# Experts' outputs returned to their rows by one single-precision one-hot product in place of three bfloat16 ones

## The chip, the cores and the metric

The kernel runs on one core of one Trainium2 chip. The metric is the device time of the whole program in microseconds (us), the median of several runs. TensorE is PE in the views (PEld is its weight load), VectorE is DVE, ScalarE is ACT, GpSimd is POOL, and SyncE, which issues most DMAs here, is SP.

## The reference, cut to what matters

Two layers of a decoder trunk on 512 positions of width 1024, all in float32. A layer is a token mixer (a recurrent block in layer 0, sparse attention in layer 1, each beside a small cross-attention) followed by a mixture of 32 gated-MLP experts, of which each position takes two. Only the mixture is touched by the change:

```python
gate = p_g * v2 / jnp.sum(v2, axis=-1, keepdims=True)
eid = (g_sel * EXPERTS_PER_GROUP + e_sel).reshape(-1).astype(jnp.int32)
y = grouped_swiglu(xt, eid, w_gate, w_up, w_down).reshape(N, TOP_K_IN_GROUP, D)
out = jnp.sum(y * gate[..., None].astype(y.dtype), axis=1)
...
# one expert: (silu(xb @ w_gate[e]) * (xb @ w_up[e])) @ w_down[e], 1024 -> 512 -> 1024
```

Every expert's rows are multiplied by that expert's three matrices, weighted, and added back to the rows of x that they came from.

## The kernel before, in words

The experts are worked off in pairs, 16 pairs in each layer. A pair is two experts with 64 slots each, so that 128 gathered rows fill the 128 partitions. For each pair six blocks of weights of 2 MB (two each of gate, up and down) are loaded by SP into a ring of nine buffers ("units", `NU = 9`). SP issues a load as soon as TensorE has read the unit that it overwrites: `pair_weights` waits on `gate_psum`, `up_psum` or `y_psum` of earlier pairs.

TensorE's order for pair n, in `pair` of its block, is written out by hand:

1. wait for the two gate blocks, then the gate product (`both`, L1390): eight k-steps for each expert, each expert on 64 of the array's columns;
2. the way back of pair n-1 for row tiles 0 and 1 (`combine_of`, `combine`, L1412);
3. wait for the two up blocks, then the up product (L1390 again);
4. the way back of pair n-1 for row tiles 2 and 3;
5. transposes of the hidden values (`hidden_T`, L1396) and of the gathered rows of pair n+1 (`tokens_T`, L1383);
6. wait for the two down blocks, then the down product (`down`, L1404), in two halves c of 512 columns.

The way back is a product with a one-hot matrix: `onehot` has for each of the 128 slots of the pair a row of 512 with a one at the position that the slot belongs to. For each of the four tiles t of 128 positions, and each half c, the outputs y of the pair are multiplied by `onehot[:, t*128:(t+1)*128]`; VectorE adds the result in PSUM to x (`add_tile`, L1949). Both operands of that product are bfloat16. So that y keeps its precision it is split into three bfloat16 parts, high, middle and low, and there are three products for each t and c that accumulate in one bank:

- ScalarE copies the half of y out of PSUM as bfloat16 (`y_hi`, L1032), VectorE subtracts that from PSUM (`y_rest`, float32, L1942), ScalarE rounds the rest (`y_mi`, L1035), VectorE subtracts again (`y_lo`, L1945);
- the semaphores `y_high`, `y_rest`, `y_mid` and `y_low` order these four steps, and TensorE waits for `y_mid` and `y_low` before it starts on tile 0.

VectorE's order for a pair is: copy the pair's slots (`cur`), add tiles 0 and 1 of pair n-1, the gated product (`hidden`, L1932), add tiles 2 and 3, copy out the transposed rows (`tokens_out`, L1926), write `onehot` (L1936), then its part of the split.

The last pair of a layer has no next pair to hide in. ScalarE and VectorE then split half 0 fully before half 1 (`split_by_half`, L1041 and L1043; `last_split`, L1980 and L1984), TensorE does all four tiles of half 0 as soon as the down product is issued and then all four of half 1 (L1478), each into a bank of its own, and VectorE adds half rows (L1992). In layer 0 the rows' norm of layer 1 follows (`row_norm`, L787), in layer 1 the four output stores (L618).

There is also a path for experts with over 64 rows; the trace shows none of its products (L1390 has 2,048 records, 32 pairs of 64).

## Time and profile before

| | |
|---|---|
| median of 3 runs | 1542.25 us (1539.33 to 1542.98) |
| profiled execution, its own time | 1538.88 us |
| its span, first to last instruction | 1537.0 us |
| mean granted TensorE clock | 0.964 of full speed |
| TensorE busy, VectorE, ScalarE | 1408.1, 599.1, 330.6 us |
| experts of layer 0, first gate product to end of last down product | 294.75 to 755.07 us |
| experts of layer 1, the same | 1064.02 to 1523.93 us |
| one-hot products (L1412) in the trace | 157.5 us busy, 660 records |

Times in the views are in us from the start of the span. A float32 product of two operands shows as two MATMUL records, a bfloat16 product as one; a few records are missing. "Busy" is the time that at least one instruction of the group covers; a record's own length is longer than its share, since matmuls overlap.

### The profile page before, as it was taken

Reading aid. Unit: us, or ns where it says so; the run is one execution under the profiler, and the core shown is the slowest. Engines: PE = TensorE matmul, PEld = TensorE weight load, DVE = VectorE, ACT = ScalarE, POOL = GpSimd, SP = SyncE. Lnnn points to the kernel's source line nnn. Section 1 sums busy time; section 2 is a strip of 40 time slices with the busy share of each in tenths; the row PEclk is TensorE's granted clock in tenths of the full one; section 3 lists DMA queues with packets and bytes.
Section 4 is the critical chain, followed back from the end, with each engine's and each line's share of the span. In section 5 each row is a group of like instructions: output and inputs, shape, how many; then the busy total and the mean of one; then the engine's idle time right before and its main releaser. Section 6 shows DMA issues by size and latency. Waiting matters only on the chain.

```text
span 1537.0 us, 16494 instructions
## 1 busy us (share of the span) xinstructions
PE 1408.1 (92%) x6169; PEld 624.4 (41%) x6233; DVE 599.1 (39%) x1102; ACT 330.6 (22%) x620; POOL 103.0 (7%) x199
## 2 busy tenths in 40 slices
PE   5999899599999989999999989995999999999987
PEld 4444645333333333333454545453333333333333
DVE  2554212333333332333539865123333333333333
ACT  3265311011011110111226755110111111111110
POOL 1000100200000000000000123002000000000000
PEclk9999999699999999999999989995999999999999
DMA  8700163599999999999820110545999999999995
GB/s 314 246 0 0 55 270 140 191 425 426 427 425 428 427 427 427 428 428 427 339 71 0 47 68 1 222 161 185 411 427 427 427 427 427 427 427 428 427 427 212
DMA packets 56250, 457.37 MB, mean 298 GB/s; under 512 B 15468, under 2 KB 20124, under 8 KB 31240
## 3 DMA queue, kind: packets, MB, share of 16 engines
q1 hardware_dynamic: 49108, 447.81, 70.4%
q0 software_dynamic: 5504, 8.68, 1.6%
q8 instruction: 33, 0.54, 0.1%
q10 hardware_dynamic: 1588, 0.20, 0.1%
q14 instruction: 17, 0.14, 0.0%
HBM read 459.50 MB, written 10.53 MB: 306 GB/s over the span
## 4 chain that ended last, share of the span: by engine, by line
PE 70%; DMA 21%; DVE 4%; ACT 2%; issue 1%; ACTq 1%; POOL 0%; DVEq 0%; SPq 0%; POOLq 0%
PE ps L1086 22%; PE ps L1390 21%; DMA arena<-in_moe_w_gate 14%; PE ps L1404 10%; DMA arena<-in_moe_w_up 6%; PE ps L1412 6%; PE ps L1336 2%; PE ps L1383 2%; PE ps L1095 1%; PE ps L1275 1%; PE ps L1316 1%; PE ps L1396 1%; PE ps L1149 1%; DMA mix<-scratch_xn,idx 0%; PE ps L1373 0%
## 5 line engine op out<-in xcount | busy, mean ns | idle before, releaser
L1390 PE MATMUL ps<-arena,xT 128*64 128x512 f32 x2048 | 462.2, 605 | 32.3 <-DMA arena<-in_moe_w_gate 25.6
L1390 PEld LDWEIGHTS ps<-arena,xT 128*64 128x64 f32 x2048 | 149.9, 139 | 328.3 <-issue 324.9
L1949 DVE TENSOR_TENSOR x<-ps,x 128x1024 f32<-128x1024 f32 x120 | 146.5, 1224 | 223.2 <-PE ps L1412 220.8
L1404 PE MATMUL ps<-arena,xT 128*64 128x512 f32 x1024 | 226.8, 595 | 0.0
L1086 PE MATMUL ps<-xT,arena 128*128 128x512 f32 x384 | 167.6, 594 | 1.1 <-issue 1.1
L1412 PE MATMUL ps<-mix,xT 128*128 128x512 bf16 x660 | 157.5, 380 | 6.4 <-issue 4.8
L1404 PEld LDWEIGHTS ps<-arena,xT 128*64 128x64 f32 x1024 | 70.7, 137 | 131.7 <-issue 127.9
L1086 PE MATMUL ps<-arena,mix 128*128 128x512 f32 x256 | 112.7, 600 | 2.8 <-DMA arena<-in_w_out 2.1
L1412 PEld LDWEIGHTS ps<-mix,xT 128*128 128x128 bf16 x720 | 65.5, 98 | 119.5 <-issue 48.7
L1086 PEld LDWEIGHTS ps<-xT,arena 128*128 128x128 f32 x384 | 72.4, 190 | 93.0 <-issue 92.1
L1932 DVE SCALAR_TENSOR_TENSOR xT<-ps,cur,xT 128x512 f32<-128x512 f32 x32 | 24.0, 751 | 210.4 <-PE ps L1390 210.4
L1942 DVE TENSOR_TENSOR mix<-ps,mix 128x512 f32<-128x512 f32 x60 | 41.5, 691 | 158.5 <-ACT mix L1032 158.5
L1026 ACT ACTIVATE xT<-ps 128x512 f32<-128x512 f32 x32 | 19.1, 597 | 388.2 <-PE ps L1396 388.2
L1032 ACT ACTIVATE mix<-ps 128x512 bf16<-128x512 f32 x60 | 35.8, 597 | 201.9 <-PE ps L1404 201.9
L1086 PEld LDWEIGHTS ps<-arena,mix 128*128 128x128 f32 x256 | 48.8, 192 | 62.7 <-issue 60.4
L692 POOL CAST idx<-tabP 128x1 int32 (+1 forms) x34 | 6.2, 184 | 969.1 <-PE ps L1383 778.9
L1022 ACT ACTIVATE xT<-ps 128x512 f32<-128x512 f32 x32 | 19.1, 597 | 233.6 <-PE ps L1390 233.6
L685 POOL TENSOR_SCALAR arena<-arena,small 128x256 f32<-128x256 f32 (+3 forms) x80 | 39.4, 510 | 294.1 <-DVE small L1672 227.3
L1926 DVE TENSOR_TENSOR xT<-ps,gains 128x512 f32<-128x512 f32 x68 | 43.8, 686 | 13.5 <-PE ps L1383 9.2
L1383 PE MATMUL ps<-ident,mix 128*128 128x128 f32 x272 | 37.8, 284 | 11.0 <-DMA mix<-scratch_xn,idx 11.0
L1802 DVE TENSOR_TENSOR x<-ps,x 128x512 f32<-128x512 f32 x16 | 11.1, 691 | 88.4 <-PE ps L1086 88.4
L1945 DVE TENSOR_TENSOR mix<-mix 128x512 bf16<-128x512 f32 x60 | 41.2, 687 | 2.9
(253 smaller groups left out, 1163.3 us busy)
## 6 DMA issues: line engine op xcount, KB each, us to landing
arena<-in_moe_w_gate SPq DMA_DIRECT2D x64, 2048.0 KB, 29.8
arena<-in_moe_w_up SPq DMA_DIRECT2D x64, 2048.0 KB, 30.8
arena<-in_moe_w_down SPq DMA_DIRECT2D x64, 2048.0 KB, 31.5
arena<-in_lru_w_in SPq DMA_DIRECT2D x2, 3072.0 KB, 16.4
arena<-in_dsa_w_in SPq DMA_DIRECT2D x1, 5120.0 KB, 16.0
arena<-in_w_mem_kv SPq DMA_DIRECT2D x2, 2048.0 KB, 9.0
scratch_xn<-arena SPq DMA_DIRECT2D x8, 512.0 KB, 8.0
arena<-in_w_out SPq DMA_DIRECT2D x1, 4096.0 KB, 13.2
```

The lines of the kernel that those rows point to most:

```text
L685: ins = pool.tensor_scalar(buf[:, h, 0:width], buf[:, h, 0:width], inv[:, h:h + 1], 1.0, ALU.mult, ALU.mult)
L1032: act.activation(y_hi[part, c, :], ps[part, BANK_Y + c, :], ACT.Copy).then_inc(q["y_high"], 1)
L1086: ins = pe.matmul(b[part, cols], l, r, start=i == 0, stop=i == len(pairs) - 1)
L1336: ins = pe.matmul(b, v_sb[:, s, :], PT_sb[:, m_ % 2, s, :], start=s == 0, stop=s == qb)
L1383: ins = pe.transpose(ps[:, BANK_XT[k // 4], (k % 4) * P:(k % 4) * P + n], xg[0:n, k::KD][:, 0:P], ident[0:n, 0:n])
L1390: ins = pe.matmul(ps[e * CAP:(e + 1) * CAP, bank, :], tokT[:, k, e * CAP:(e + 1) * CAP], rows_in[u][:, k, :], start=k == 0, stop=k == KD - 1)
L1404: ins = pe.matmul(ps[e * CAP:(e + 1) * CAP, BANK_Y + c, :], hT[:, j, e * CAP:(e + 1) * CAP], rows_down[u][:, j, c * 512:(c + 1) * 512], st ...
L1412: ins = pe.matmul(ps[:, 4 + 2 * (t % 2) + c, :], onehot[part, t * P:(t + 1) * P], y[part, c, :], start=q == 0, stop=q == 2)
L1926: dve.tensor_tensor(tokT[:, 4 * q:4 * q + 4, :], ps[:, BANK_XT[q], :].rearrange("p (k n) -> p k n", k=4), gains[:, 3 * L + 2, 4 * q:4 * q ...
L1942: dve.tensor_tensor(y_rest[part, c, :], ps[part, BANK_Y + c, :], y_hi[part, c, :], ALU.subtract).then_inc(q["y_rest"], 1)
L1945: dve.tensor_tensor(y_lo[part, c, :], y_rest[part, c, :], y_mi[part, c, :], ALU.subtract).then_inc(q["y_low"], 1)
L1949: dve.tensor_tensor(x[:, t, :], ps[:, b:b + 2, :].rearrange("p a n -> p (a n)"), x[:, t, :], ALU.add).then_inc(s_, 1)
```

## The change

The three bfloat16 parts go. ScalarE copies each half of y once, as float32, into `y_sb`; `onehot` becomes float32 and moves from the xT area into the mix area that the parts leave free; each one-hot product is one float32 product. VectorE's two subtractions, ScalarE's second rounding and their semaphores go, in the loop, in the last pair and in the path for full experts. The special orders for the last pair shrink to the copies and the adds (`last_adds`). VectorE gains one wait at the head of `pair`, for its own `onehot` of the pair before (`g_done`), ahead of the copy to `cur`.

```diff
@@ -366,15 +366,13 @@
 
 
 
-        onehot = flatT[:, 1024:1280].bitcast(BF16)
         silu = flatT[:, 1280:1792]
         h_sb = flatT[:, 1792:2304]
         hT = flatT[:, 2304:2816].rearrange("p (j n) -> p j n", j=KF)
         flatM = mix[:, :, :].rearrange("p a b -> p (a b)")
         xg = flatM[:, 0:D]
-        y_rest = flatM[:, 1024:2048].rearrange("p (c n) -> p c n", c=2)
-        y_parts = [flatM[:, 2048 + 512 * q:2560 + 512 * q].bitcast(BF16).rearrange("p (c n) -> p c n", c=2) for q in range(3)]
-        y_hi, y_mi, y_lo = y_parts
+        y_sb = flatM[:, 1024:2048].rearrange("p (c n) -> p c n", c=2)
+        onehot = flatM[:, 2048:2560]
         HALF = [slice(0, CAP), slice(CAP, P)]
         route_area = flatT[:, 2816:4096]
 
@@ -431,8 +429,7 @@
         landed = [sem(f"landed{u}") for u in range(NU)]
         gathered = sem("gathered")
         idx_ready, cur_ready = sem("idx_ready"), sem("cur_ready")
-        names = ["xt_psum", "xt_sbuf", "gate_psum", "up_psum", "silu_done", "h_done", "ht_psum", "ht_sbuf", "y_psum", "y_high", "y_rest",
-                 "y_mid", "y_low",
+        names = ["xt_psum", "xt_sbuf", "gate_psum", "up_psum", "silu_done", "h_done", "ht_psum", "ht_sbuf", "y_psum", "y_sbuf",
                  "g_done", "c_psum", "c_added"]
         m = {n: sem(n) for n in names}
         ov = [{n: sem(f"ov{L}_{n}") for n in names + ["landed", "cur", "idx", "gathered"]} for L in range(2)]
@@ -1025,34 +1022,22 @@
                     act.wait_ge(q["ht_psum"], n + 1)
                     act.activation(hT, ps[:, BANK_HT, :].rearrange("p (j n) -> p j n", j=KF), ACT.Copy).then_inc(q["ht_sbuf"], 1)
 
-                def split(q, n, part=slice(0, P)):
+                def outputs(q, n, part=slice(0, P)):
 
                     for c in range(2):
                         act.wait_ge(q["y_psum"], n * 2 + (1 + c))
-                        act.activation(y_hi[part, c, :], ps[part, BANK_Y + c, :], ACT.Copy).then_inc(q["y_high"], 1)
-                    for c in range(2):
-                        act.wait_ge(q["y_rest"], n * 2 + (1 + c))
-                        act.activation(y_mi[part, c, :], y_rest[part, c, :], ACT.Copy).then_inc(q["y_mid"], 1)
-
-                def split_by_half(q, n):
-
-                    for c in range(2):
-                        act.wait_ge(q["y_psum"], n * 2 + (1 + c))
-                        act.activation(y_hi[:, c, :], ps[:, BANK_Y + c, :], ACT.Copy).then_inc(q["y_high"], 1)
-                        act.wait_ge(q["y_rest"], n * 2 + (1 + c))
-                        act.activation(y_mi[:, c, :], y_rest[:, c, :], ACT.Copy).then_inc(q["y_mid"], 1)
-
-                def pair(n, first=False, last=False):
+                        act.activation(y_sb[part, c, :], ps[part, BANK_Y + c, :], ACT.Copy).then_inc(q["y_sbuf"], 1)
+
+                def pair(n, first=False):
                     silu_of(m, n)
                     hidden_out(m, n)
                     if not first:
                         act.wait_ge(m["c_psum"], n * NT)
-                    (split_by_half if last else split)(m, n)
+                    outputs(m, n)
 
                 pair(NP * L, first=L == 0)
-                with act.Fori(1, NP - 1) as i:
+                with act.Fori(1, NP) as i:
                     pair(i + NP * L)
-                pair(NP * L + NP - 1, last=True)
                 o = ov[L]
                 act.wait_ge(ld["ovl"], 16 * (L + 1))
                 n_ov = act.value_load(ov_n[0:1, 0:1], min_val=0, max_val=OVMAX)
@@ -1061,7 +1046,7 @@
                     with act.Fori(0, n_ov) as i:
                         silu_of(o, i, slice(0, CAP))
                         hidden_out(o, i)
-                        split(o, i, slice(0, CAP))
+                        outputs(o, i, slice(0, CAP))
                     act.wait_ge(ov_added[L], 1)
 
 
@@ -1408,17 +1393,15 @@
                 def combine(t, s_, part=slice(0, P)):
 
                     for c in range(2):
-                        for q, y in enumerate(y_parts):
-                            ins = pe.matmul(ps[:, 4 + 2 * (t % 2) + c, :], onehot[part, t * P:(t + 1) * P], y[part, c, :],
-                                            start=q == 0, stop=q == 2)
+                        ins = pe.matmul(ps[:, 4 + 2 * (t % 2) + c, :], onehot[part, t * P:(t + 1) * P], y_sb[part, c, :],
+                                        start=True, stop=True)
                     ins.then_inc(s_, 1)
 
                 def combine_of(n, ts, started=True):
 
                     for t in ts:
                         if t == 0:
-                            pe.wait_ge(m["y_mid"], n * 2 + 2)
-                            pe.wait_ge(m["y_low"], n * 2 + 2)
+                            pe.wait_ge(m["y_sbuf"], n * 2 + 2)
                             pe.wait_ge(m["g_done"], n + 1)
                         if started or t >= 2:
                             pe.wait_ge(m["c_added"], n * NT + (t - 1))
@@ -1471,12 +1454,10 @@
                 pe.wait_ge(m["xt_sbuf"], 2 * (NP + 1) * (L + 1))
                 pe.wait_ge(m["g_done"], last + 1)
                 for c in range(2):
-                    pe.wait_ge(m["y_mid"], last * 2 + (1 + c))
-                    pe.wait_ge(m["y_low"], last * 2 + (1 + c))
+                    pe.wait_ge(m["y_sbuf"], last * 2 + (1 + c))
                     for t in range(NT):
-                        for q, y in enumerate(y_parts):
-                            ins = pe.matmul(ps[:, last_bank(t, c), :], onehot[:, t * P:(t + 1) * P], y[:, c, :],
-                                            start=q == 0, stop=q == 2)
+                        ins = pe.matmul(ps[:, last_bank(t, c), :], onehot[:, t * P:(t + 1) * P], y_sb[:, c, :],
+                                        start=True, stop=True)
                         ins.then_inc((half_psum, m["c_psum"])[c], 1)
 
                 o = ov[L]
@@ -1497,8 +1478,7 @@
                         hidden_T(o["ht_psum"], CAP)
                         pe.wait_ge(o["ht_sbuf"], i + 1)
                         down((2,), o["y_psum"])
-                        pe.wait_ge(o["y_mid"], i * 2 + 2)
-                        pe.wait_ge(o["y_low"], i * 2 + 2)
+                        pe.wait_ge(o["y_sbuf"], i * 2 + 2)
                         pe.wait_ge(o["g_done"], i + 1)
                         for t in range(NT):
                             if t >= 2:
@@ -1935,15 +1915,6 @@
                 def one_hot(c, s_, part=slice(0, P)):
                     dve.tensor_scalar(onehot[part, :], iota_tok[part, :], c[part, 0:1], None, ALU.is_equal).then_inc(s_, 1)
 
-                def split(q, n, part=slice(0, P)):
-
-                    for c in range(2):
-                        dve.wait_ge(q["y_high"], n * 2 + (1 + c))
-                        dve.tensor_tensor(y_rest[part, c, :], ps[part, BANK_Y + c, :], y_hi[part, c, :], ALU.subtract).then_inc(q["y_rest"], 1)
-                    for c in range(2):
-                        dve.wait_ge(q["y_mid"], n * 2 + (1 + c))
-                        dve.tensor_tensor(y_lo[part, c, :], y_rest[part, c, :], y_mi[part, c, :], ALU.subtract).then_inc(q["y_low"], 1)
-
                 def add_tile(t, s_):
                     b = 4 + 2 * (t % 2)
                     dve.tensor_tensor(x[:, t, :], ps[:, b:b + 2, :].rearrange("p a n -> p (a n)"), x[:, t, :], ALU.add).then_inc(s_, 1)
@@ -1956,6 +1927,8 @@
                         add_tile(t, m["c_added"])
 
                 def pair(n, p, first=False, second=False, last=False):
+                    if L or not first:
+                        dve.wait_ge(m["g_done"], n)
                     dve.tensor_copy(cur[:], tabP[:, p, :] if isinstance(p, int) else
                                     tabP[:, bass.ds(p, 1), :].rearrange("p a b -> p (a b)")).then_inc(cur_ready, 1)
                     if not first:
@@ -1969,19 +1942,9 @@
                     tokens_out(m["xt_psum"], n + (L + 2), m["xt_sbuf"])
                     one_hot(cur[:], m["g_done"])
                     if last:
-                        last_split(n)
-                    else:
-                        split(m, n)
-
-                def last_split(n):
-
-                    def rest(c):
-                        dve.wait_ge(m["y_high"], n * 2 + (1 + c))
-                        dve.tensor_tensor(y_rest[:, c, :], ps[:, BANK_Y + c, :], y_hi[:, c, :], ALU.subtract).then_inc(m["y_rest"], 1)
-
-                    def low(c):
-                        dve.wait_ge(m["y_mid"], n * 2 + (1 + c))
-                        dve.tensor_tensor(y_lo[:, c, :], y_rest[:, c, :], y_mi[:, c, :], ALU.subtract).then_inc(m["y_low"], 1)
+                        last_adds(n)
+
+                def last_adds(n):
 
                     def add(t, c):
                         if c == 0:
@@ -1992,12 +1955,7 @@
                         dve.tensor_tensor(xh, ps[:, last_bank(t, c), :], xh, ALU.add).then_inc((half_added, m["c_added"])[c], 1)
 
                     dve.wait_ge(m["c_added"], n * NT)
-                    rest(0)
-                    low(0)
-                    rest(1)
-                    add(0, 0)
-                    low(1)
-                    for t in range(1, NT):
+                    for t in range(NT):
                         add(t, 0)
                     for t in range(NT):
                         add(t, 1)
@@ -2025,7 +1983,6 @@
                         dve.wait_ge(o["up_psum"], i + 1)
                         dve.wait_ge(o["silu_done"], i + 1)
                         hidden(ov_cur[:, :], o["h_done"], slice(0, CAP))
-                        split(o, i, slice(0, CAP))
                         for t in range(NT):
                             dve.wait_ge(o["c_psum"], i * NT + (t + 1))
                             add_tile(t, o["c_added"])
```

## Rows read from the trace of the kernel before

**Rows 1.** The page: busy time by engine; GB/s moved in 40 equal slices.

```profile
PE 1408.1 (92%) x6169; PEld 624.4 (41%) x6233; DVE 599.1 (39%) x1102; ACT 330.6 (22%) x620; POOL 103.0 (7%) x199
...
GB/s 314 246 0 0 55 270 140 191 425 426 427 425 428 427 427 427 428 428 427 339 71 0 47 68 1 222 161 185 411 427 427 427 427 427 427 427 428 427 427 212
```

**Rows 2.** Gate-to-gate windows: us; busy PE, PEld, DVE, ACT, POOL; PEclk, DMA, GB/s.

```profile
320.02:347.68 27.66, 27.45 (x133) 10.43 (x132) 10.08 (x13) 3.54 (x6) 1.21 (x2) 1.00 1.01 428
...
514.42:544.78 30.36, 27.75 (x131) 10.85 (x133) 11.45 (x16) 4.72 (x9) 1.18 (x2) 1.00 1.01 428
...
666.48:697.00 30.52, 29.41 (x132) 10.88 (x134) 8.93 (x12) 2.69 (x5) 1.19 (x2) 0.94 1.00 427
...
727.14:755.07 27.93, 27.70 (x130) 10.89 (x134) 9.91 (x13) 2.91 (x5) 0.00 (x0) 1.00 0.88 361
```

**Rows 3.** Waits of PE, layer 0: total us, times, longest.

```profile
PE ps L1390 <- DMA arena<-in_moe_w_gate: 11.8, 7, 2.2
```

**Rows 4.** Timeline of pair 1, layer 0: start, us, engine, line.

```profile
320.02 7.04 PE L1390 MATMUL ps<-arena,xT 128*64 128x512 f32 x32
...
321.48 1.47 DVE L1945 TENSOR_TENSOR mix<-mix 128x512 bf16<-128x512 f32 x2
...
327.21 2.54 PE L1412 MATMUL ps<-mix,xT 128*128 128x512 bf16 x11 [0.16 <-issue]
...
329.68 7.09 PE L1390 MATMUL ps<-arena,xT 128*64 128x512 f32 x32
336.70 2.76 PE L1412 MATMUL ps<-mix,xT 128*128 128x512 bf16 x11
...
339.30 0.63 PE L1396 MATMUL ps<-ident,xT 128*128 128x128 f32 x4
...
342.07 0.48 DVE L1936 TENSOR_SCALAR xT<-iota_tok,cur 128x512 bf16<-128x512 f32 x1
```

**Rows 5.** Groups by line and shape: busy us, mean ns, idle before.

```profile
L1412 PE MATMUL ps<-mix,xT 128*128 128x512 bf16 x660 | 157.5, 380 | 6.4 <-issue 4.8
L1086 PE MATMUL ps<-arena,mix 128*128 128x512 f32 x256 | 112.7, 600 | 2.8 <-DMA arena<-in_w_out 2.1 <-DVE mix L1784 0.7
L1412 PEld LDWEIGHTS ps<-mix,xT 128*128 128x128 bf16 x720 | 65.5, 98 | 119.5 <-issue 48.7
L1086 PEld LDWEIGHTS ps<-arena,mix 128*128 128x128 f32 x256 | 48.8, 192 | 62.7 <-issue 60.4 <-DMA arena<-in_w_out 2.3
...
L1942 DVE TENSOR_TENSOR mix<-ps,mix 128x512 f32<-128x512 f32 x60 | 41.5, 691 | 158.5 <-ACT mix L1032 158.5
```

**Rows 6.** Timeline of PE in a float32 stream of layer 1.

```profile
970.48 27.70 PE L1086 MATMUL ps<-arena,mix 128*128 128x512 f32 x64 [0.72 <-DVE mix L1784]
998.02 1.04 PE L1095 MATMUL ps<-ident,arena 128*128 128x128 f32 x8
```

**Rows 7.** Timeline behind the last down product of layer 0.

```profile
747.96 7.09 PE L1404 MATMUL ps<-arena,xT 128*64 128x512 f32 x32
...
755.10 0.60 ACT L1041 ACTIVATE mix<-ps 128x512 bf16<-128x512 f32 x1 [1.32 <-PE ps L1404]
755.21 2.54 PE L1478 MATMUL ps<-mix,xT 128*128 128x512 bf16 x11 [0.16 <-issue]
...
757.72 4.27 DVE L1992 TENSOR_TENSOR x<-ps,x 128x512 f32<-128x512 f32 x7
...
760.28 1.06 ACT L787 ACTIVATE arena<-x 128x1024 f32<-128x1024 f32 x1 [1.39 <-DVE x L1992]
```

**Rows 8.** Timeline of layer 1: second gate, last gate, last down, last adds.

```profile
1090.35 7.04 PE L1390 MATMUL ps<-arena,xT 128*64 128x512 f32 x32
...
1496.05 4.51 PE L1390 MATMUL ps<-arena,xT 128*64 128x512 f32 x20 [1.65 <-DMA arena<-in_moe_w_gate]
...
1516.84 7.09 PE L1404 MATMUL ps<-arena,xT 128*64 128x512 f32 x32
...
1526.60 4.27 DVE L1992 TENSOR_TENSOR x<-ps,x 128x512 f32<-128x512 f32 x7
```

## Prediction

> **What bounds the kernel now.** I read the page first. TensorE is busy for 92% of the span, but the row of GB/s also stands at 425 to 428 through both stretches of experts [rows 1], so two candidates lie nearly level there, and shares cannot tell them apart. So I cut layer 0's experts into windows from one gate product to the next [rows 2]. Pairs 1 to 6 each take 27.66 us (one of six alike stands), with TensorE busy for 27.45 of it: TensorE sets the pace. Pair 7 is the turn. From pair 8 on a window takes 30.4 us (727.14 − 514.42 = 212.7 over 7 pairs), while TensorE's work is no more than it was: now the weights set the pace. The waits say the same: the gate product waits for its blocks 7 times, at most 2.2 us each [rows 3]. The reader is to see a race: the stretch starts with nine units loaded; TensorE, at 27.66 a pair, eats that lead against a DMA that needs 30.4, and it is gone after seven pairs. Layer 1 ends in such a wait too [rows 8].
>
> So time added on TensorE costs its full size in the early pairs, and in the later ones only what exceeds the cover of the DMA. The question is what one way back costs before and after.
>
> **The price of the product, before.** In the timeline of pair 1 [rows 4] the first half of the way back goes from 327.21 to the up product at 329.68, 2.47 us, and the second from 336.70 to the transposes at 339.30, 2.60 us. Sum 5.07 us for 24 bfloat16 matmuls (4 tiles, 2 halves, 3 parts), 0.211 us each.
>
> **After.** There are 8 float32 products of 128x128 by 128x512. None stands at that line, but the output projection has the same shape: L1086 out of arena and mix shows 256 records [rows 5] where the program has 4 tiles by 2 halves by 8 steps by 2 layers = 128 products. So a float32 product is two records. One uninterrupted stretch of 64 records runs from 970.48 until the next line starts at 998.02 [rows 6]: 27.54 / 64 = 0.430 us a record, 0.861 a product, 4.1 times a bfloat16 one. Then the new way back is 8 × 0.861 = 6.88 us, against 5.07: **1.81 us more a pair**. Three cheap products are replaced by one that costs over four.
>
> Here the Trainium skill can be read either way. Its page "Perfetto Trace Analysis", section "Engine Utilization", puts the mode FP32_LOW_HIGH at half the array's rate; a product would then cost 0.42 us, the way back 3.4 us, and the change would save 1.7 us a pair. "FP8 and Floating Point Precision", section "TensorE Precision Notes", counts four passes for true FP32, so 6.75 us by the bfloat16 row. The count of records sides with the second.
>
> Bounds of the 1.81: the lowest takes the old groups by their own length (2.54 + 2.76 less the 0.1 that a record overlaps the next, 5.20), so 1.68. The highest takes 7.04 us for the 32 records of the gate product [rows 4], which also are 16 slots of two passes each, so 7.04 − 5.07 = 1.97; the 0.16 us that the first load leaves idle [rows 4] grows by the longer load, 192 against 98 ns [rows 5], by 0.09 at up to two places: 2.15 in all. I take 1.81, from the row of the same shape.
>
> **The removed split.** VectorE loses four instructions and ScalarE two in each pair, but the split of pair 0 ends at 322.95 (321.48 + 1.47) and its product starts at 327.21 [rows 4]: 4.3 us early, behind the gate product. VectorE is busy 10.1 of 27.66 us [rows 2]. Removing hidden work gives nothing inside the loop. The new ScalarE copy has the old one's shape and lies behind the same gate product. The one-hot writes float32 where it wrote bfloat16, 0.48 us at 342.07 [rows 4]; even doubled it ends long before 354.8 (327.21 + 27.66), when it is needed. The new wait on `g_done` is for VectorE's own earlier instruction; behind it stand the copy to `cur` and the adds, which wait for TensorE anyway. All of these cost nothing as long as the 7 us gate product covers them.
>
> **What TensorE's pace becomes.** 27.66 + 1.81 = 29.47 us a pair, just below the DMA's 30.4. So TensorE eats the lead by 0.9 a pair and not by 2.7, and never reaches its end. Pair 1's gate starts at 320.02; at 29.47 the last pair's gate (pair 15) starts at 320.02 + 14 × 29.47 = 732.6, against 727.14 when its blocks let it start before. TensorE would be 5.5 us behind the weights, and its waits are gone. The last down product ends at 320.02 + 15 × 29.47 = 762.1, against 755.05 (747.96 + 7.09 [rows 7]): **+7.0 us**. In layer 1: 1090.35 + 442.05 = 1532.4 against 1523.9 (1516.84 + 7.09 [rows 8]): **+8.5 us**. The gain of the vanished waits is already inside these numbers. So is the granted clock: pairs 1 to 6 have 1.00, the 2.4 GHz level, and 0.94 shows only where a wait stood before the pair [rows 2].
>
> **The ends of the layers.** Here the split was not hidden: half 1's copy starts at 755.10, the last add ends at 757.72 + 4.27 = 761.99 [rows 7], 6.9 us behind the down product. After the change the copy of half 0 is done under the down product, that of half 1 under half 0's products, and TensorE runs 8 float32 products without a break: 0.16 + 6.88 = 7.04, and one add of about 0.8 with its start follows: 7.85. So the saved split is eaten by the dearer products: +0.9 us. In layer 0 the next layer begins with ScalarE's squares of row tile 0, at 760.28, 5.2 behind the down product [rows 7]; then five of the eight products and an add are needed, 0.16 + 4.3 + 0.8 = 5.3. So layer 1 starts 7.0 + 0.1 = 7.1 later. In layer 1 the stores follow the last adds: 8.5 + 0.9 = 9.4, less some 0.5 by which the last store had waited for the three before it (an estimate: four issues took 2.9 us): 8.9.
>
> **Sum.** 7.1 + 8.9 = 16.0 us. On the profiled execution, 1538.88 (span 1537.0 and 1.9 around it), that is 1554.9. The median of the runs is 3.4 higher; with it, 1558.3. The runs differ by 3.6 us with a DMA that sets the pace in half of the pairs; if TensorE sets it in all, part of that goes. I forecast **1557**, about 1.0% slower. About 0.3% (4.6 us) is what a measurement here can tell from no change.
>
> **Rivals.**
>
> *The DMA covers it.* If the way back costs less than computed, the last gate product still waits for its weights. That decides at a period of (727.14 − 320.02) / 14 = 29.08 us in layer 0 and (1496.05 − 1090.35) / 14 = 28.98 in layer 1 [rows 8], a way back of 6.4 us, 0.40 a record. Then only the last pair's 1.4 and a tail of about +0.7 are paid, 2 us a layer: 1542.25 + 4 = 1546. For it: the margin is only 0.4 us a pair. Against it: 0.430 is taken from 64 records. I give 0.10.
>
> *Faster: one record a product.* Should the one-hot product run as one record of 0.43 us, the way back is 3.44, 1.6 less. The loop's end stays with the DMA; the last pair gains 1.6, and the tail falls from 6.9 to about 4.5 (copy 0.6, four products 1.7 behind half 0's, add 0.8, and starts), 4 us a layer: 1534. It decides below 5.07 us for the way back. For it: nothing in the rows. Against it: every float32 product counted shows two records. 0.04. This is the case that the page with half rate would give.
>
> *Weight loads come out of cover.* If each of the 16 loads of 192 ns stood ahead of its record, the way back would be 16 × 0.622 = 9.95, a pair 32.5 us, and 15 pairs in two layers about 30 × 3.07 = 92 us more than the forecast: 1649. It would need TensorE's loads not to overlap; in the 64-record stretch 64 loads of 192 ns would add 12.3 us to 27.5 and do not [rows 5, 6]. 0.02. "TensorE: Matmul & The Clock Gate", section "The mechanism", says that loads overlap running matmuls only when the row group differs; here it does not differ, and the trace shows the overlap all the same.
>
> *The slower TensorE starves the DMA.* Units come free up to 1.8 us later in each pair. If the DMA then idles over 5.5 us in the first pairs, waits return at the end, some 3 us a layer more: 1563. Against it: from 307 us on the GB/s row is flat [rows 1], and loads are queued ahead. 0.08.
>
> **The numbers.** Forecast 0.76, the rivals 0.10, 0.04, 0.02 and 0.08. Within the forecast the bounds of the way back, 1.68 to 2.15, give 15 × (−0.13 to +0.34) = −2 to +5 us a layer, so 12 to 26 us in all, 1551 on the profiled execution to 1568 on the median; its upper end needs both costly assumptions at once. I set the range at 1549 to 1565, which leaves out most of the first rival, all of the second and third. Faster by over 0.3%: 0.04. Within: half of the first rival and a little of the forecast's low edge, 0.07. Slower: 0.89.
>
> **What would show it.** Right: at the changed line some 512 float32 records of 0.43 us (256 products); gate-to-gate windows of 29.3 to 29.6 us in pairs 1 to 14 alike; the gate product's waits on its blocks near zero; GB/s a little below 427; the last adds about 7.8 us behind the last down product. Wrong: waits on the gate blocks still at 2 us in the late pairs (first rival), about 256 records (second), idle time of over 1 us ahead of each one-hot product (third). The prediction is wrong above all if the period is not 27.66 + 1.8.

## The result

The changed kernel takes 1553.69 us (median of 4 runs, 1552.87 to 1555.98), the kernel before 1540.88 beside it (4 runs, 1539.33 to 1542.98): 1.0085 times as long, 95% interval 1.0066 to 1.0103. That is 12.8 us, or 0.85%, slower. The forecast was 1557, with a range of 1549 to 1565. The profiled executions differ by 14.0 us (spans 1537.0 and 1551.0), and the reading below goes by them. A second, larger comparison of the same two kernels (among the experiments) gave 1553.64 and 1540.96.

The page of the changed kernel, the span and the GB/s in 40 slices, against [rows 1]:

```profile
span 1551.0 us, 15815 instructions
...
GB/s 316 239 0 0 55 288 133 204 422 427 427 427 425 427 429 426 428 426 428 245 92 1 61 53 1 244 144 207 424 426 429 426 426 428 428 428 426 428 427 123
```

The rate of the loads stays at its old level, 422 to 429 GB/s inside the two stretches of experts, so the longer way back does not make the DMA idle. In both kernels the weights of layer 0 have arrived by 745 us (210 GB/s from 740 to 745 before, 246 after), while TensorE's last down product now ends 8 us later: it has more of its stretch without loads beside it, and the last slices fall from 339 to 245 and from 212 to 123.

The groups of the changed line and of its neighbours (mean ns of one record, idle time before them):

```profile
L1375 PE MATMUL ps<-arena,xT 128*64 128x512 f32 x2048 | 454.9, 597 | 3.1 <-DVE xT L1906 3.1
...
L1396 PE MATMUL ps<-mix 128*128 128x512 f32 x480 | 222.0, 605 | 0.0
...
L1396 PEld LDWEIGHTS ps<-mix 128*128 128x128 f32 x480 | 86.2, 189 | 134.8 <-issue 134.8
```

480 records are 30 pairs by 8 products by two. They cover 222.0 us, where the bfloat16 ones covered 157.5 [rows 5]. The gate and up products (L1375, before L1390) no longer wait for any DMA; what is left, 3.1 us, is the first gate of each layer. The 11.8 us of [rows 3] are gone.

Windows from one gate product to the next, the first and the last pair of layer 0 with a whole way back in them (columns as in [rows 2]):

```profile
320.18:349.70 29.52, 29.52 (x126) 11.12 (x124) 7.71 (x9) 2.39 (x4) 1.21 (x2) 1.00 1.01 421
733.55:763.18 29.63, 29.63 (x127) 10.98 (x123) 7.33 (x8) 2.39 (x4) 0.00 (x0) 1.00 0.88 348
```

TensorE is busy in every microsecond of both; the clock is at its upper level, 2.4 GHz (granted 1.00), throughout. The timeline of pair 1, against [rows 4]:

```profile
320.18 7.04 PE L1375 MATMUL ps<-arena,xT 128*64 128x512 f32 x32
327.14 3.70 PE L1396 MATMUL ps<-mix 128*128 128x512 f32 x8
330.78 7.09 PE L1375 MATMUL ps<-arena,xT 128*64 128x512 f32 x32
337.79 3.70 PE L1396 MATMUL ps<-mix 128*128 128x512 f32 x8
341.33 0.63 PE L1381 MATMUL ps<-ident,xT 128*128 128x128 f32 x4
```

From start to next start a half of the way back takes 3.64 and 3.54 us, where it took 2.47 and 2.60: 2.11 us more. From the start of the gate product to the first half it is 6.96 us, where it was 7.19: the 0.16 us of idle time there are gone, and the records overlap a little. Over 14 pairs the period is (733.55 − 320.18) / 14 = 29.53 us, and 29.53 − 27.66 = 1.87 us a pair, forecast 1.81.

The end of layer 0, against [rows 7]:

```profile
756.16 7.09 PE L1389 MATMUL ps<-arena,xT 128*64 128x512 f32 x32
...
763.18 7.13 PE L1459 MATMUL ps<-mix 128*128 128x512 f32 x16
...
768.55 1.06 ACT L784 ACTIVATE arena<-x 128x1024 f32<-128x1024 f32 x1 [2.68 <-DVE x L1955]
...
770.35 0.69 DVE L1955 TENSOR_TENSOR x<-ps,x 128x512 f32<-128x512 f32 x1 [0.17 <-PE ps L1459]
```

The float32 products run on behind the last down product without a break, and the last add ends 771.04 − 763.18 = 7.86 us behind it, where it was 6.92.

Where the time came from, as offsets of the changed profile against the one before:

| | before | after | offset | forecast |
|---|---|---|---|---|
| layer 0: pair 1's gate | 320.02 | 320.18 | +0.2 | 0 |
| end of the last down product | 755.05 | 763.18 | +8.1 | +7.0 |
| last add | 761.99 | 771.04 | +9.05 | +7.9 |
| layer 1: pair 1's gate | 1090.35 | 1095.63 | +5.3 | +7.1 |
| end of the last down product | 1523.93 | 1538.64 | +14.7 | +15.6 |
| end of the span | 1537.0 | 1551.0 | +14.0 | +16.0 |

After the change the end of a down product is taken as the start of the next product, which the last record overlaps by 0.07 us. The two loops cost 8.0 and 9.4 us, and between the last add of layer 0 and pair 1 of layer 1, where the change edits nothing, 3.8 us come back.

### The profile page after: what moved, and what is told of

The parts are those of the page before. It is cut to its first block, busy times and chain, and to the rows that moved or that the text cites. A ratio compares the mean times of both kernels' runs of the same rounds, so it can differ in the third digit from the quotient of the medians.

```text
span 1551.0 us, 15815 instructions
## 1 busy us (share of the span) xinstructions
PE 1462.2 (94%) x5977; PEld 642.2 (41%) x5977; DVE 523.0 (34%) x974; ACT 293.8 (19%) x556; POOL 103.0 (7%) x199
## 4 chain that ended last, share of the span: by engine, by line
PE 92%; DVE 3%; ACT 2%; issue 1%; DMA 1%; ACTq 1%; POOL 0%; DVEq 0%; POOLq 0%
PE ps L1375 29%; PE ps L1071 22%; PE ps L1389 14%; PE ps L1396 14%; PE ps L1368 2%; PE ps L1321 2%; PE ps L1080 1%; PE ps L1381 1%; PE ps L1260 1%; PE ps L1301 1%; PE ps L1459 1%; DMA mix<-scratch_xn,idx 0%; PE ps L1358 0%; PE ps L1191 0%; PE ps L1215 0%
## 5 line engine op out<-in xcount | busy, mean ns | idle before, releaser
L1375 PE MATMUL ps<-arena,xT 128*64 128x512 f32 x2048 | 454.9, 597 | 3.1 <-DVE xT L1906 3.1
L1375 PEld LDWEIGHTS ps<-arena,xT 128*64 128x64 f32 x2048 | 145.9, 138 | 302.4 <-issue 302.4
L1389 PE MATMUL ps<-arena,xT 128*64 128x512 f32 x1024 | 226.8, 595 | 0.0
L1396 PE MATMUL ps<-mix 128*128 128x512 f32 x480 | 222.0, 605 | 0.0
L1396 PEld LDWEIGHTS ps<-mix 128*128 128x128 f32 x480 | 86.2, 189 | 134.8 <-issue 134.8
L1389 PEld LDWEIGHTS ps<-arena,xT 128*64 128x64 f32 x1024 | 70.7, 137 | 131.8 <-issue 127.9
L1029 ACT ACTIVATE mix<-ps 128x512 f32<-128x512 f32 x64 | 38.2, 597 | 215.3 <-PE ps L1389 215.3
L1368 PEld LDWEIGHTS ps<-ident,mix 128*128 128x128 f32 x272 | 34.7, 196 | 11.2 <-issue 11.2
L1071 PE MATMUL ps<-arena 128*128 128x256 f32 (+4 forms) x156 | 35.8, 413 | 2.5 <-DVE arena L1519 2.5
```

The source lines that it names most:

```text
L1029: act.activation(y_sb[part, c, :], ps[part, BANK_Y + c, :], ACT.Copy).then_inc(q["y_sbuf"], 1)
L1071: ins = pe.matmul(b[part, cols], l, r, start=i == 0, stop=i == len(pairs) - 1)
L1368: ins = pe.transpose(ps[:, BANK_XT[k // 4], (k % 4) * P:(k % 4) * P + n], xg[0:n, k::KD][:, 0:P], ident[0:n, 0:n])
L1375: ins = pe.matmul(ps[e * CAP:(e + 1) * CAP, bank, :], tokT[:, k, e * CAP:(e + 1) * CAP], rows_in[u][:, k, :], start=k == 0, stop=k == KD - 1)
L1389: ins = pe.matmul(ps[e * CAP:(e + 1) * CAP, BANK_Y + c, :], hT[:, j, e * CAP:(e + 1) * CAP], rows_down[u][:, j, c * 512:(c + 1) * 512], st ...
L1396: ins = pe.matmul(ps[:, 4 + 2 * (t % 2) + c, :], onehot[part, t * P:(t + 1) * P], y_sb[part, c, :], start=True, stop=True)
```

## The experiments

The theory: TensorE's longer way back sets the pace of all pairs, and before, the weights had covered that pace in the late pairs. So of 30 pairs by 1.87 = 56 us of added TensorE work only some 17 are felt in the two loops, because the DMA's pace had already cost the rest. Rivals: the loss comes from the layers' ends or from contention; every microsecond of TensorE counts; the removed split had been worth something.

**Lighter loads.** If the weights were the cover, the cover can be taken away: half of each down block is not loaded, in both kernels.

```diff
-sp.dma_start(rows_down[u], src.rearrange("a (p j) n -> p (a j) n", j=KF)).then_inc(done, 16)
+sp.dma_start(rows_down[u][:, :, 0:512], src.rearrange("a (p j) n -> p (a j) n", j=KF)[:, :, 0:512]).then_inc(done, 16)
```

The kernel before:

> The kernel before, with only half of each down block loaded (1 MB of 2 MB; the other half of the buffer holds old data, so the result is not the reference's). A pair's weights then need about 25 us in place of 30.4, less than TensorE's 27.66. If TensorE's work is felt in full wherever the weights don't cover it, all pairs after the first take 27.66 us: the last down product of layer 0 ends near 735 (755 before), layer 1's stretch shortens by a like 19, in all about 1502 us. Rival, that the weights do not set the pace in the late pairs: no change, 1541.

Measured: 1502.26 us (1500.04 to 1504.84; ratio to the kernel before 0.9753, 0.9734 to 0.9772). A window of a late pair, from one down product to the next:

```profile
701.54:729.20 27.66, 27.66 (x134) 10.43 (x133) 10.08 (x13) 3.54 (x6) 1.18 (x2) 1.00 0.65 245
```

The changed kernel:

> The changed kernel with the same halved load of the down blocks (result not the reference's). TensorE already sets the pace in all pairs at 29.5 us, so nothing is to be gained: 1554 us, windows of 29.5 us. The difference to the kernel before with the same lighter load is then 30 pairs by 1.86 us minus little, some 52 us, where it was 13 with the full load. Rival, that the changed kernel's loss comes from the ends of the layers or from a contention with the loads: the difference stays near 13, or falls with the load.

Measured: 1553.68 us (1552.84 to 1553.98; ratio 1.0082, 1.0065 to 1.0099). A late pair:

```profile
696.85:726.37 29.52, 29.52 (x125) 11.12 (x124) 7.66 (x9) 2.39 (x4) 1.19 (x2) 1.00 0.91 364
```

Both came out as expected. The lighter load saves 38 us in the kernel before and nothing in the changed one, and the price of the change rises from 13 to 51.4 us, near the full 56. In the loops it is the full 56: from pair 1's gate to the end of the last down product each layer with the lighter load takes 415.0 us in the kernel before and 443.0 in the changed one, 28.0 = 15 × 1.87. So the price is TensorE's, and the DMA's pace had hidden most of it. Contention with the loads is out: a lighter load would have made the changed kernel faster.

**One product fewer.** The changed kernel with seven of the eight products in each way back inside the loop.

```diff
                     for c in range(2):
+                        if c == 1 and t in (3,):
+                            continue
                         ins = pe.matmul(ps[:, 4 + 2 * (t % 2) + c, :], onehot[part, t * P:(t + 1) * P], y_sb[part, c, :],
```

> The changed kernel, which leaves out one of the eight float32 products of each way back inside the loop (tile 3, half 1), so that the result is not the reference's. A way back is then 6.1 us and a pair of TensorE's work 28.65, below the 29.08 at which the weights take over again. Theory: waits on the gate blocks return in the last pairs, the last pair's gate starts near 727 and not 721, and the time is the one of before plus about 1 us for the last pair and 0.9 for the end in each layer: 1545 us. Rival, that every microsecond taken off TensorE is gained: 1554 minus 30 times 0.88, 1527.

Measured: 1540.05 us (10 runs; ratio 0.9999, 0.9989 to 1.0009). That is 5 us under the theory's 1545 and 13 over the rival's 1527. The last gate product of layer 0 does stand where the weights let it, with the one wait on them that returned:

```profile
727.58 7.09 PE L1375 MATMUL ps<-arena,xT 128*64 128x512 f32 x32 [1.12 <-DMA arena<-in_moe_w_gate]
```

In layer 1 no such wait returned, and this trace shows why: the pair's period is 29.0 us (1090.65 to 1496.73 in 14), not 28.65. With one product fewer a wait comes out that the product had covered. From the waits of TensorE's own weight load (PEld) in layer 0 (us in total, times, longest), the transposes of the next rows behind VectorE's add of tile 2:

```profile
PEld ps L1368 <- DVE x L1922: 3.8, 15, 0.3
```

That is 0.25 us in each of the 15 pairs, most of the 0.35 that are missing: from the start of the transposes of the hidden values to the down product pair 1 takes 1.71 us here, 1.46 in the changed kernel.

So this kernel sits at the bend, the period at which the weights and TensorE are level (29.08 and 28.98 by the forecast's sum), not clearly below it. It does not show that the weights stopped the gain: 0.25 of the 0.35 us that are missing in each pair are a wait of TensorE on VectorE, and in layer 1 the weights held nothing up. The theory had put this kernel 3.8 us above the one before. Between the profiles it is 1.2: its last add of layer 0 is 2.5 us later than before and layer 1's pair 1 only 0.3 (1090.65), so 2.2 us come back between them, which are taken up with the run after next; another 1.6 are missing behind the last down product of layer 1 (12.4 us to the end, before 13.07, forecast 0.9 more); and the two loops cost 1.2 more than the theory had. Most of the other 2.4 us of the 5 are the base: the theory added to 1541, and the profiled execution of the kernel before took 1538.88.

**One product more.** The other side of the bend: one product is done twice.

```diff
                                         start=True, stop=True)
+                    if t == 3:
+                        ins = pe.matmul(ps[:, 4 + 2 * (t % 2) + c, :], onehot[part, t * P:(t + 1) * P], y_sb[part, c, :],
+                                        start=True, stop=True)
                     ins.then_inc(s_, 1)
```

> The changed kernel with one of the eight float32 products of each way back done twice inside the loop (tile 3, half 1; the second overwrites the first with the same values). Theory: TensorE sets the pace in all pairs now, so 0.88 us more a pair are felt in full, 30 by 0.88 = 26 us: 1580. Together with the kernel that leaves one product out, which lost its 0.88 us a pair only down to the pace of the weights, this shows the bend. Rival, that the loop still has cover: less than 15 us more.

Measured: 1583.45 us (1582.0 to 1583.74; ratio 1.0272, 1.0251 to 1.0293), 29.8 us over the changed kernel. Pair 1:

```profile
321.48:351.86 30.38, 30.38 (x128) 11.50 (x126) 7.71 (x9) 2.39 (x4) 1.21 (x2) 1.00 1.01 425
```

30.38 − 29.53 = 0.85 us a pair, 25.6 us in 30 pairs, all of it felt. The other 4 us are not in the loops: pair 1's gate is 1.3 us later in layer 0 (321.48), where nothing of the way back has run, and between the last add of layer 0, 14.2 us later than in the changed kernel, and layer 1's pair 1, 17.3 later, another 3.1 are lost: 2.0 in layer 1's mixer and 1.1 in its first gate and up products. Such shifts in unedited stretches turn up in several profiles here.

**The end of a layer alone.** The kernel before in its loop, the changed kernel in the last pair of each layer: one float32 copy, float32 products, adds without the split between them.

```diff
-act.activation(y_hi[:, c, :], ps[:, BANK_Y + c, :], ACT.Copy).then_inc(q["y_high"], 1)
-act.wait_ge(q["y_rest"], n * 2 + (1 + c))
-act.activation(y_mi[:, c, :], y_rest[:, c, :], ACT.Copy).then_inc(q["y_mid"], 1)
+act.activation(y_sb[:, c, :], ps[:, BANK_Y + c, :], ACT.Copy).then_inc(q["y_sbuf"], 1)
...
-for q, y in enumerate(y_parts):
-    ins = pe.matmul(ps[:, last_bank(t, c), :], onehot[:, t * P:(t + 1) * P], y[:, c, :], start=q == 0, stop=q == 2)
+ins = pe.matmul(ps[:, last_bank(t, c), :], onehot32[:, t * P:(t + 1) * P], y_sb[:, c, :], start=True, stop=True)
```

> The other part of the change alone: three bfloat16 parts inside the loop as before, but the last pair of each layer as in the changed kernel (one float32 copy and float32 products, VectorE's adds in the same order). Theory: the last add comes 0.9 us later behind the last down product, 7.8 in place of 6.9; of this some 0.5 is given back in layer 1's start, because the adds of the row tiles come out spaced and ScalarE starts its norms earlier. If TensorE's clock in the first products of layer 1 depends on the shorter gap ahead of them, a further 1.7 us is given back there. So 1539 to 1542 us. Rival, that the end of a layer carries much of the loss: over 1545.

Measured: 1540.18 us (12 runs; ratio 0.9997, 0.9986 to 1.0008). The end of a layer is no part of the loss. The trace shows the 7.86 us (765.03 − 757.17) and what gives them back. These are three rows of the first product of layer 1 behind the gap at the layers' boundary, from the kernel before, the changed kernel and this one, one block each:

```profile
771.92 8.78 PE L1149 MATMUL ps<-xT,arena 128*64 128x512 f32 x32 [2.88 <-issue]
```

```profile
780.43 7.09 PE L1134 MATMUL ps<-xT,arena 128*64 128x512 f32 x32 [1.61 <-issue]
```

```profile
774.42 7.09 PE L1153 MATMUL ps<-xT,arena 128*64 128x512 f32 x32 [1.61 <-issue]
```

The same 32 records take 8.78 us behind a gap of 2.88 and 7.09 behind one of 1.61. The windows of these products, before and after, give the clock (the column before the DMA share):

```profile
771.92:780.70 8.78, 8.78 (x33) 3.21 (x33) 3.91 (x2) 0.00 (x0) 0.00 (x0) 0.81 0.53 153
```

```profile
780.43:787.50 7.07, 7.07 (x33) 2.66 (x33) 3.91 (x2) 0.00 (x0) 0.00 (x0) 1.00 0.80 247
```

Length times clock is 7.1 us in both, so the clock is the whole difference. The idle time ahead of a product does not decide the clock by itself. In the loop of the kernel before, two gate products behind waits alike:

```profile
575.45 7.09 PE L1390 MATMUL ps<-arena,xT 128*64 128x512 f32 x32 [2.18 <-DMA arena<-in_moe_w_gate]
...
605.77 8.73 PE L1390 MATMUL ps<-arena,xT 128*64 128x512 f32 x32 [2.23 <-DMA arena<-in_moe_w_gate]
```

Of its nine gate products behind waits of 2.15 to 2.24 us, six took 7.09 and three 8.73 to 8.79. So it is shown that the changed end of layer 0 brings the faster first product; that the shorter gap is the reason is likely, and not shown.

The gap is shorter since the float32 products are the slower partner: the adds of the row tiles come out 0.86 us apart, ScalarE starts its norms 2.5 us before the last add (768.55 against 771.04) and no longer 1.7 (760.28 against 761.99), and the transposes and their copies follow closer.

**Two parts.** The kernel before without the low part. If the rate of TensorE's work counts, it should gain much; by the theory, little.

```diff
         y_hi, y_mi, y_lo = y_parts
+        y_parts = y_parts[0:2]
...
-                                            start=q == 0, stop=q == 2)
+                                            start=q == 0, stop=q == 1)
...
-                            pe.wait_ge(m["y_low"], n * 2 + 2)
```

> The kernel before with two bfloat16 parts in place of three (the low part left out, so y keeps some 16 bits). A way back costs 3.4 us and not 5.07. Theory: the weights set the pace of the late pairs either way, so only the last pair's 1.7 us and some 0.7 at the end are gained in each layer: 1536 us. Rival, that every microsecond taken off TensorE is gained: 30 by 1.7, 1490.

Measured: 1538.79 us (12 runs; ratio 0.9982, 0.9973 to 0.9992). The least time of all kernels with whole loads, but less of a gain than expected. Its last pairs show why: not only the gate product waits for its blocks. From the timeline, layer 1's last pair:

```profile
1496.17 7.09 PE L1391 MATMUL ps<-arena,xT 128*64 128x512 f32 x32 [1.58 <-DMA arena<-in_moe_w_gate]
1503.41 1.68 PE L1413 MATMUL ps<-mix,xT 128*128 128x512 bf16 x7 [0.16 <-issue]
1505.89 7.09 PE L1391 MATMUL ps<-arena,xT 128*64 128x512 f32 x32 [0.80 <-DMA arena<-in_moe_w_up]
```

The up product waits 0.80 us more, so the first half of the saved 1.7 us is lost to the up blocks even in the last pair. In layer 0 the last pair's gate product starts 1.3 us later than before (727.14), and it is slow:

```profile
728.43 8.78 PE L1391 MATMUL ps<-arena,xT 128*64 128x512 f32 x32 [1.96 <-DMA arena<-in_moe_w_gate]
```

Its down product there ends at 756.53, 1.5 us behind that of the kernel before. This kernel also has the bfloat16 end, a gap of 2.94 us at the boundary, and the slow first product behind it:

```profile
772.61:781.33 8.72, 8.72 (x33) 3.13 (x33) 3.92 (x2) 0.00 (x0) 0.00 (x0) 0.80 0.53 151
```

**The split kept.** One part of the change alone: the float32 product of a copy, with the bfloat16 split and its waits left in place beside it.

```diff
+act.activation(y_sb[part, c, :], ps[part, BANK_Y + c, :], ACT.Copy).then_inc(q["y_sbuf"], 1)
 act.activation(y_hi[part, c, :], ps[part, BANK_Y + c, :], ACT.Copy).then_inc(q["y_high"], 1)
...
-for q, y in enumerate(y_parts):
-    ins = pe.matmul(ps[:, 4 + 2 * (t % 2) + c, :], onehot[part, t * P:(t + 1) * P], y[part, c, :], start=q == 0, stop=q == 2)
+ins = pe.matmul(ps[:, 4 + 2 * (t % 2) + c, :], onehot[part, t * P:(t + 1) * P], y_sb[part, c, :], start=True, stop=True)
```

> One part of the change alone: the kernel before with its whole split into three bfloat16 parts and its waits kept on VectorE and ScalarE, but the way back as one float32 product of a copy (two more ScalarE copies a pair). If the removed split was hidden in the loop and is covered by half 0's products at the end of a layer, the time is that of the changed kernel, 1554 within 1.5. Rival, that removing the split gave something back: slower than the changed kernel by up to 30 times 0.8 us, 1557 to 1575.

Measured: 1556.9 us (1555.65 to 1558.14; ratio 1.0105, 1.0088 to 1.0122), 3 us over the changed kernel and outside the 1.5 allowed. Inside the loop nothing differs; a window:

```profile
331.56:361.09 29.53, 29.53 (x126) 11.12 (x125) 10.08 (x13) 4.51 (x8) 1.21 (x2) 1.00 1.01 428
```

VectorE is busy 10.08 us here and 7.7 in the changed kernel, and the pair takes the same 29.53. So the two were run once more, together, the changed kernel unaltered:

> The changed kernel unaltered, on the same chip and beside the next one, for a comparison of the two that does not rest on four runs each: 1553.7 us within 1.5.

Measured: 1553.64 us (6 runs; ratio 1.0080, 1.0067 to 1.0093).

> The float32 product with the whole bfloat16 split kept beside it, once more, since its first time stood 3 us above the changed kernel while every gate-to-gate window agreed. If the kept split costs only the wait of 0.2 us that its trace shows at each layer's end, the two agree within 1 us when run together, and the 3 us were the clock in the first products of the layers. If the split does cost something there, it stays 2 to 4 us slower than the changed kernel beside it.

Measured: 1555.89 us (5 runs; ratio 1.0093, 1.0079 to 1.0106). It stays 2.3 us slower, as the second of the two expectations had it. The traces show a wait of 0.19 us on the split at each layer's end:

```profile
1541.58 7.10 PE L1481 MATMUL ps<-xT,mix 128*128 128x512 f32 x16 [0.19 <-DVE mix L1988]
```

VectorE's last steps of the split also stand between its adds. Counted from the end of the last down product's record, the last add of layer 0 ends 0.2 us later than in the changed kernel (8.02 against 7.79 us), and in layer 1 the first store is issued 0.4 us later (5.72 against 5.30). From that issue to the end of the span is another 1.0 us more (8.0 against 7.0), but that is not the split at work: it is 7.8 to 8.0 us in all six profiles of kernels made from the one before, among them the one with the changed end alone, whose last pair has no split, and 7.0 in the five of the changed kernel and its variants. The first profile of this kernel shows the same 1.6 us in all. The rest of the 4.0 us between these two profiles lies where the edit touches nothing: 2.0 in layer 1's mixer, 1.2 in layer 1's first gate and up products, less 0.8 ahead of pair 1 of layer 0; the loops agree. So the removed split was free inside the loop, and some 0.6 us of the 2.3 are seen to be its own, at the layers' ends; the rest stays open.

## Why the prediction was right

*What bounds the kernel.* Right, and shown: with the cover of the weights taken away the price rose from 13 to 51 us; with more TensorE work it was felt in full, and with 1.7 us a pair less than before (two parts) the time fell by 2 us and not by 51. The kernel with one product fewer does not count here, since another wait held it just above the weights' pace.

*The price of the product.* Right, and nearer than it deserved: 1.87 us a pair for 1.81. A float32 product is two records; a half of the way back is eight records in 3.54 to 3.64 us, 0.44 to 0.45 each with the changes of line, forecast 0.43. So the way back took 7.18 us and not 6.88, 0.30 more, and the step ahead of it, which the sum had left as it was, became 0.23 shorter. The two misses nearly cancel. The two loops therefore cost 1 us more each than the sum had (8.0 and 9.4 for 7.0 and 8.5). "FP8 and Floating Point Precision" of the Trainium skill, section "TensorE Precision Notes", counts four passes for true FP32; by the 5.07 us for three bfloat16 products that would be 6.76 us a way back (an estimate from that page), and these rows, at 7.18, lie 6% above it. What "Perfetto Trace Analysis" of the Trainium skill, section "Engine Utilization", says of half rate fits one record, 0.43 against 0.211 us, and not the product of two.

*The idle time ahead of the first load.* Its bound was for a longer gap; it vanished. The first record now starts as the gate product ends; the change has one wait where two stood, but which part of it removed the gap is not shown. With the overlap it is the 0.23 us a pair above, inside the 1.87.

*The removed split.* Inside the loop free, as forecast. Outside it up to 2.3 us that the sum did not have, of which 0.6 are traced to it.

*The weights stay ahead.* Right: the last gate starts at 733.55, forecast 732.6, without a wait. One sign hardly came, a rate of the loads a little below 427 GB/s: it stands at 422 to 429. By the forecast's own numbers it need not fall, since TensorE at 29.5 us a pair still takes weights faster than the DMA's 30.4 brings them.

*The end of a layer.* Right: 7.86 us for a forecast 7.85.

*The boundary of the layers: the term that was mis-sized.* The forecast carried +7.1 from layer 0 into layer 1. Measured is +9.05 at the last add and +5.3 at pair 1's gate. Of the 3.8 us in between, 0.5 are the closer norms (from the last add to the first product 9.39 us, before 9.93), 1.7 the first product of layer 1, which ran at a mean granted clock of 0.81 before and 1.00 after (between the two levels of 1.2 and 2.4 GHz, and at the upper), and 1.6 the first gate and up products (64 records; 16.87 us before, 15.29 after):

```profile
1064.02 16.87 PE L1390 MATMUL ps<-arena,xT 128*64 128x512 f32 x64 [1.54 <-DVE xT L1926]
```

```profile
1070.88 15.29 PE L1375 MATMUL ps<-arena,xT 128*64 128x512 f32 x64 [1.54 <-DVE xT L1906]
```

These 1.6 us are the clock too. Windows of the two:

```profile
1064.02:1080.89 16.87, 16.87 (x64) 5.69 (x64) 0.00 (x0) 0.60 (x1) 8.44 (x9) 0.83 0.44 138
```

```profile
1070.88:1086.17 15.29, 15.29 (x64) 5.26 (x64) 0.00 (x0) 0.60 (x1) 8.45 (x9) 0.91 0.46 133
```

Length times clock is 13.9 to 14.0 us here in all eleven profiles. The 1.7 go with the end of layer 0 in every profile taken: 8.78 us behind gaps of 2.88 to 2.94 in the three kernels that end in bfloat16 products, 7.09 behind 1.50 to 1.62 in the eight profiles of kernels that end in float32 ones. The 1.6 do not go with anything found: behind the same gap of 1.54 these products take 16.6 to 16.9 us in the three kernels with the old end, and anything from 15.3 to 16.9 in the eight profiles with the new one. Both profiles of the changed kernel have 15.3, its variants 16.4 to 16.8, so it is not shown that the change brings them.

At the very end +0.4 us was forecast and −0.7 measured: the span ends 12.36 us behind the last down product, before 13.07. The four stores, before and after:

```profile
1529.16 2.91 SPq L618 DMA_DIRECT2D out<-x  x4
```

```profile
1544.02 2.95 SPq L615 DMA_DIRECT2D out<-x  x4
```

The first is issued 5.3 us behind the end of the last down product's record, before 5.2, where the forecast had the stores 0.4 later; the others follow it at once. From there to the end are 7.0 us, before 7.8. That the end's products do not bring this is shown by the kernel with the changed end alone, which has 8.0; what does stays open.

Between the profiles the sum of 16.0 met 14.0: the loops were 2 us dearer than forecast, the boundary 2.9 and the very end 1.1 cheaper. Between the medians it was 12.8. So the total is nearer than its terms, which is luck.

*The rivals.* None decided. The first came within 0.45 us a pair of doing so: the kernel with one product fewer lies at that edge. Against the other three stand 480 records for 240 products, no idle time ahead of them, and loads that run on at 422 to 429 GB/s.

## What to carry to other kernels

Price a product by a row of its own type before counting products: three bfloat16 products of a split operand are cheaper on TensorE than one float32 product of it, 5.1 us against 7.2 here, where the other operand (zeros and ones) loses nothing as bfloat16, and the split is nearly free as long as VectorE and ScalarE have idle time and a product to hide behind. Where a load and an engine run nearly level, work out the period at which the lead changes hands (29.08 us here); below it a cheaper engine gains next to nothing (two parts for three: 0.2%), above it each microsecond is paid as often as the loop runs. Taking the cover away on purpose, by halving a load, shows in one pair of runs how much of a price is hidden.

## What the runs showed of the hardware that was not expected

- The first product behind a boundary can cost 1.7 us of 7 by its clock alone: 8.78 us at a mean granted 0.81, against 7.07 at 1.00, with 1.3 us more idle time ahead of it. A slower end of the stage before shortened that gap, and gave back 2.2 us, more than the 0.9 us by which it was slower. The length of the gap alone does not decide: behind waits of 2.15 to 2.24 us in the loop of the kernel before, 32 records of the same shape took 7.09 us six times and 8.73 to 8.79 three times.
- Profiles of kernels that differ only in the experts' part differ by up to 2 us in stretches that no edit touches: pair 1's gate of layer 0 stands between 319.58 and 321.48 us, layer 1's mixer takes 283.2 to 285.3, and its first gate and up products 15.3 to 16.9, by their clock. A change below 0.2% of this kernel cannot be traced to its line from one profile each.
